# A hybrid encoder step on eight cores: the first two groups rebuilt around TensorE transposes

**Trace summary.** How to read it: one execution, slowest core, us unless ns; L and a number is a source line. 1 busy time by engine, 2 the same in 40 slices (tenths; PEclk the granted TensorE clock), 3 DMA queues, 4 the chain that set the end, 5 groups by cost and what they waited for, 6 DMA issues and landing times.

```text
span 1338.3 us, 21487 instructions; the slowest of 8 cores (1330.1 to 1338.3 us)
## 1 busy us (share of the span) xinstructions
PE 1175.9 (88%) x6786; PEld 549.4 (41%) x6786; DVE 995.0 (74%) x1460; ACT 734.1 (55%) x1261; POOL 770.6 (58%) x564
## 2 busy tenths in 40 slices
PE   2387866899999989999999999999999989999964
PEld 0133323344444434454545444444444444544431
DVE  1465547687878789777778798878778797877785
ACT  2135426356565746565665547474756556564662
POOL 0125403375848576665657575757576565756575
PEclk9589988899999999999999999999999999999976
DMA  9786584635351655244434636244426544433463
GB/s 288 250 251 192 158 252 140 193 119 130 103 149 69 159 168 194 71 155 114 142 95 150 199 101 182 87 115 138 127 82 194 174 173 96 142 68 127 95 203 123
DMA packets 161250, 199.64 MB, mean 149 GB/s; under 512 B 107306, under 2 KB 114474, under 8 KB 160116
## 3 DMA queue, kind: packets, MB, share of 16 engines
q1 hardware_dynamic: 160828, 197.16, 49.2%
q10 hardware_dynamic: 312, 1.10, 0.2%
HBM read 137.35 MB, written 35.45 MB: 129 GB/s over the span
## 4 chain that ended last, share of the span: by engine, by line
PE 37%; issue 21%; DVE 15%; POOL 14%; DMA 8%; ACT 3%; SPq 0%; POOLq 0%; DVEq 0%; ACTq 0%
PE bank L305 37%; POOL QD L1414 5%; POOL KI L1412 4%; DMA WOG<-w_ada 2%; DMA X<-w_adaf 2%; DVE ST L1100 2%; DVE MIXB L1149 2%; DVE E L1139 2%; DVE KT L1148 1%; POOL MIXA L1401 1%; DVE XU L1015 1%; POOL RST L1353 1%; DVE WOG L1049 1%; DVE XU L1007 1%; POOL RSV L1343 1%
## 5 line engine op out<-in xcount | busy, mean ns | idle before, releaser
L305 PE MATMUL bank<-HT,Win 128*128 128x512 bf16 (+1 forms) x2720 | 600.4, 373 | 39.0 <-ACT VH L706 25.6
L305 PEld LDWEIGHTS bank<-HT,Win 128*128 128x128 bf16 x2720 | 249.1, 99 | 323.6 <-issue 59.7
L305 PE MATMUL bank<-Win,HT 128*128 128x512 bf16 (+1 forms) x1048 | 242.5, 385 | 22.0 <-DMA HT<-XU 18.0
L1380 POOL TENSOR_TENSOR SBF<-ST,DEC 128x512 bf16<-128x512 f32 x124 | 205.4, 1661 | 56.2 <-DVE ST L1100 52.9
L1100 DVE SCALAR_TENSOR_TENSOR ST<-ST,DEC,bank 128x128 f32<-128x128 f32 x496 | 138.3, 338 | 35.8 <-PE bank L305 26.9
L1401 POOL TENSOR_TENSOR MIXA<-SG,KI 128x512 bf16<-128x512 f32 (+1 forms) x68 | 99.2, 1461 | 113.8 <-DVE KI L1120 113.8
L1361 POOL TENSOR_TENSOR X<-X,SHF 128x1024 f32<-128x1024 f32 x60 | 158.7, 2654 | 4.1 <-DVE X L1059 4.1
L305 PEld LDWEIGHTS bank<-Win,HT 128*128 128x128 bf16 (+1 forms) x1048 | 101.9, 99 | 140.6 <-issue 31.2
L1412 POOL TENSOR_TENSOR KI<-TH,EI 128x512 bf16<-128x512 f32 x64 | 89.1, 1392 | 108.8 <-ACT EI L752 105.5
L305 PE MATMUL bank<-WOG,MIXA 128*128 128x512 bf16 x512 | 128.6, 390 | 17.0 <-DVE WOG L1049 14.4
L1007 DVE SCALAR_TENSOR_TENSOR XU<-XU,RSTD,GB 128x1024 f32<-128x1024 f32 x64 | 120.7, 1886 | 7.7 <-DMA SHB<-modscr 5.9
(11 more groups left out here) (160 smaller groups left out, 1540.4 us busy)
## 6 DMA issues: line engine op xcount, KB each, us to landing
XU<-xp SPq DMA_DIRECT2D x63, 512.0 KB, 5.4
X<-xp SPq DMA_DIRECT2D x60, 512.0 KB, 6.0
yp<-X SPq DMA_DIRECT2D x60, 512.0 KB, 3.6
X<-w_ada SPq DMA_DIRECT2D x8, 1024.0 KB, 8.3
X<-w_adaf SPq DMA_DIRECT2D x8, 1024.0 KB, 7.5
SG<-w_out SPq DMA_DIRECT2D x14, 512.0 KB, 5.9
X<-w_in SPq DMA_DIRECT2D x6, 1024.0 KB, 14.7
WOG<-w_in SPq DMA_DIRECT2D x5, 1024.0 KB, 15.3
```

The lines of the kernel that those rows point to most:

```text
L305: return nc.tensor.matmul(out, lhsT, rhs, start=start, stop=True, skip_group_check=True)
L1380: nc.gpsimd.tensor_tensor(SBF[:, n, :, :], S[:], dec.unsqueeze(2).broadcast_to([128, 4, 128]), ALU.mult).then_inc(s_sbf.sem, 1)
```

**Timings so far.**

| what | value |
| --- | --- |
| measured time, median of 3 | 1344.6 us (1344.12 to 1345.29) |
| the profiled execution's own time; its span | 1339.92 us; 1338.3 us on the slowest core |
| spans of the eight cores | 1330.1 to 1338.3 us |
| busy over the span: PE, DVE, ACT, POOL | 88%, 74%, 55%, 58% |
| PE busy: 0 to 40, 40 to 70, 70 to 100, 100 to 130 us | 13.05, 11.73, 24.05, 25.64 us |
| PE busy: 130 to 160, 160 to 200, 200 to 240, 320 to 1250 us | 24.05, 27.76, 24.84, 890.75 us |
| granted clock: 0 to 40, 40 to 70, 70 to 100, 320 to 1250 us | 0.89, 0.52, 0.89, 1.00 |
| DMA rate in the 6 us slices from 12 to 43 us | 327 to 344 GB/s |
| moved by DMA, 0 to 245 us | 54.76 MB |
| a chunk of w_adaf in the chain of waits: load, then cast on ACT | 8.60 us, 1.92 us |
| waits of PE for VH (ACT), 245 to 1250 us | 25.6 us in 14 waits |

**Task.**

```python
mod = jax.nn.silu(c) @ w_ada + b_ada                  # w_ada (1024, 3072), one row per sequence
shift, scale, gate = jnp.split(mod, 3, axis=-1)
h = rmsnorm(x, norm_g) * (1.0 + scale[:, None]) + shift[:, None]
z = h @ w_in                                          # w_in (1024, 3584): u v ga q f i gb
v = layernorm(v, ln_v_g, ln_v_b)
a_out = u * (Wm @ v + b_sp) * silu(ga)                # 128-position chunks, 4 groups
o, S_fin = hgrn2_chunkwise(silu(q), 1 - fg, i, log(fg), S0, block)
b_out = rmsnorm(o, gnorm_g) * silu(gb)
x = x + gate[:, None] * (concat(a_out, b_out) @ w_out)
shift_f, scale_f = jnp.split(silu(c) @ w_ada_f + b_ada_f, 2, axis=-1)
y = rmsnorm(x, g_final) * (1.0 + scale_f[:, None]) + shift_f[:, None]
```

**Modification.** Iterations 0 and 1 get orders of their own on all engines. The eight w_ada chunks load ahead of x. The rows of scale and shift are spread to 128 partitions by matmuls with a matrix SEL whose first row is one, and copied by ACT; the DRAM copies stay for the later sequences. The transposes of groups 0 and 1, and of KI of group 0, are matmuls against an identity, copied out by ACT (by DVE for two tiles of group 1). The twelve later chunks use three slots, and their matmuls stand at the places listed in MODF_AT, from the end of iteration 0 on. Loads of w_out and x are reordered, and the w_out products stand inside iteration 1. In every iteration the first final scaling stands ahead of the fourth statistic, and in iterations 5, 9 and 13, which rebuild WOG, its first product too.

```diff
-    slot_of = [n % 5 for n in range(22)] + [n % 2 for n in range(12)]
+    slot_of = [n % 5 for n in range(22)] + [2, 4, 0, 1, 2, 0, 1, 2, 0, 1, 2, 0]
...
         for c in (2, 3, 0, 1):
-            take(pe, ("mod", c), s_gsh, (4, 5, 1, 2)[c])
...
+        pe.wait_ge(s_sel.sem, 1)
+        for m in range(4):
+            b = take(pe, ("bc", m), s_bc, m + 1)
+            pe.wait_ge(s_gsh.sem, (2, 4, 5, 6)[m])
+            mm(b[:, 0:512], SEL[:, :], (GR6, SHR)[m // 2][:, m % 2, :], True).then_inc(s_bcm.sem, 1)
...
+                pe.wait_ge(*((tp_done(g, t)[0].sem, tp_done(g, t)[1]) if g < 2 else (d_ht[t].sem, d_ht[t].done(g))))
...
+    def pe_tp(pe, g, t):
+        for c in range(2):
+            sg, v = tp_done(g, t)
+            b = take(pe, ("tp", g, t, c), sg, v - 1 + c)
+            if c == 0:
+                pe.wait_ge(s_h.sem, s_h.at(g, t))
+            for j in range(4):
+                i = mm(b[:, j * 128:(j + 1) * 128], hx(t)[:, (4 * c + j) * 128:(4 * c + j + 1) * 128], IDN[:, :], j == 0)
+            i.then_inc(s_tp.sem, 1)
+    def pe_ktp(pe):
+        for h in range(4):
+            b = take(pe, ("ktp", h), s_kte, h + 1)
+            pe.wait_ge(s_ki.sem, s_ki.at(0, h))
+            for t in range(4):
+                i = mm(b[:, t * 128:(t + 1) * 128], KI[:, h, t * 128:(t + 1) * 128], IDN[:, :], t == 0)
+            i.then_inc(s_ktp.sem, 1)
...
-            pe.wait_ge(d_kt.sem, d_kt.done(p))
+            pe.wait_ge(s_kte.sem if p == 0 else d_kt.sem, 4 if p == 0 else d_kt.done(p))
...
+    MODF_AT = {(0, "i", 0): 0, (0, "i", 1): 1, (1, "tp", 3): 2, (1, "v", 0): 3, (1, "v", 2): 4, (1, "f", 1): 5,
+               (1, "f", 2): 6, (1, "q", 0): 7, (1, "q", 1): 8, (1, "q", 2): 9, (1, "q", 3): 10, (1, "gb", 0): 11}
...
+        if it < 2:
+            pe_tp(pe, g, 0)
+            pe_tp(pe, g, 1)
+        if it == 1:
+            pe_tp(pe, g, 2)
+            pe_tp(pe, g, 3)
+            pe_modf(pe, it, "tp", 3)
         for t in range(4):
             pe_v(pe, g, t)
+            if it == 0 and t < 2:
+                pe_tp(pe, g, t + 2)
+            pe_modf(pe, it, "v", t)
         for h in range(4):
             pe_fm(pe, g, "f", h, OF, s_f, (s_th, s_th.at(g, h)))
+            if it == 1 and h == 1:
+                pe_ktp(pe)
             if h % 2:
                 pe_ds(pe, p, h - 1)
+            pe_modf(pe, it, "f", h)
...
             if n >= 3:
                 act.wait_ge(s_mod.sem, n - 2)
             nc.scalar.activation(WBA[n % 3], STG[slot_of[n]], AF.Copy)._wait_ge(d_stg[slot_of[n]].sem, stg_in(n)).then_inc(s_caa.sem, 1)
+        for t in range(3):
+            act_sq(act, 0, t)
+        act_bc(act, 0)
+        act_bc(act, 1)
+        act_sq(act, 0, 3)
+        act_bc(act, 2)
+        act_bc(act, 3)
+        act.wait_ge(s_gsh.sem, 6)
+        act.dma_start(out=modscr[:, 3, :].rearrange("b (j c) -> b j c", j=2), in_=GR6).then_inc(d_scr.sem, 16)
+        act.dma_start(out=modscr[:, 4, :].rearrange("b (j c) -> b j c", j=2), in_=SHR).then_inc(d_scr.sem, 16)
         for t in range(4):
-            act_sq(act, 0, t)
...
+    def act_tpe(act, g, t):
+        if g == 1 and t == 0:
...
+        for c in range(2):
+            nc.scalar.activation(HT[:, 4 * c:4 * c + 4, t * 128:(t + 1) * 128], g4(bank_of["tp", g, t, c][:, 0:512]), AF.Copy)._wait_ge(
+                s_tp.sem, 8 * g + 2 * t + c + 1).then_inc(s_tpe.sem, 1)
...
+    def act_bc(act, m):
+        nc.scalar.activation((GB, SHB)[m // 2][:, m % 2 * 512:m % 2 * 512 + 512], bank_of["bc", m][:, 0:512], AF.Copy)._wait_ge(
+            s_bcm.sem, m + 1).then_inc(s_bc.sem, 1)
...
-        dve_cast_w(dve, it, 1)
         for t in range(4):
-            if t >= 2:
-                dve_wout(dve, sq, t - 2)
+            if t == 3:
+                dve_fin(dve, q, 0)
+                dve_wout(dve, sq, 0)
             dve_bn(dve, g, t)
-        dve_fin(dve, q, 0)
+        dve_wout(dve, sq, 1)
         dve_nb(dve, g)
-        dve_cast_w(dve, it, 2)
...
+    def dve_iter0(dve):
+        dve_cast_w(dve, 1)
+        for t in range(4):
+            dve_bn(dve, 0, t)
+        dve_nb(dve, 0)
+        dve_cast_w(dve, 2)
+        dve_cast_w(dve, 3)
+        dve_xm(dve, 1, 0)
+        dve_h(dve, 1, 0)
+        dve_cast_w(dve, 4)
+        dve_xm(dve, 1, 1)
+        dve_h(dve, 1, 1)
+        dve_cast_w(dve, 5)
+        dve_xm(dve, 1, 2)
+        dve_h(dve, 1, 2)
...
+    def dve_iter1(dve):
+        dve_bn(dve, 1, 0)
+        dve_modr(dve, 0)
+        dve_cast_f(dve, 4)
+        for t in (1, 2, 3):
+            dve_bn(dve, 1, t)
+        dve_nb(dve, 1)
+        dve_cast_f(dve, 6)
+        dve_st(dve, 0, 0)
+        dve_st(dve, 0, 1)
+        dve_cast_f(dve, 8)
+        dve_st(dve, 0, 2)
+        dve_st(dve, 0, 3)
+        dve_modr(dve, 1)
+        dve_cast_f(dve, 10)
+        dve_xm(dve, 2, 0)
+        dve_st(dve, 0, 4)
+        dve_h(dve, 2, 0)
+        dve_st(dve, 0, 5)
+        dve_xm(dve, 2, 1)
+        dve_st(dve, 0, 6)
+        dve_h(dve, 2, 1)
...
+        for n in range(2, 5):
+            sp_stage(sp, n)
         sp.dma_start(out=GR6, in_=b_ada[:, 1024:2048].partition_broadcast(6)).then_inc(d_row.sem, 16)
         sp.dma_start(out=SHR, in_=b_ada[:, 0:1024].partition_broadcast(6)).then_inc(d_row.sem, 16)
         sp.dma_start(out=NGR, in_=ng_row.partition_broadcast(6)).then_inc(d_row.sem, 16)
-        for n in range(2, 5):
+        for n in range(5, 8):
             sp_stage(sp, n)
         for t in range(4):
             sp_xn(sp, 0, t)
-        for n in range(5, 13):
+        for n in range(8, 16):
             sp_stage(sp, n)
-        sp_ht(sp, 0)
-        for t in range(3):
-            sp_xn(sp, 1, t)
-        for n in range(13, 20):
+        sp_xn(sp, 1, 1)
+        sp_xn(sp, 1, 2)
+        sp_stage(sp, 16)
+        sp_xn(sp, 1, 0)
+        for n in range(17, 20):
             sp_stage(sp, n)
         sp_xn(sp, 1, 3)
-        for n in range(20, 24):
+        sp_stage(sp, 20)
+        sp_stage(sp, 21)
+        sp.wait_ge(cast_of(18)[0].sem, cast_of(18)[1])
+        sp.wait_ge(s_mod.sem, 8)
+        sp.dma_start(out=MODR[0], in_=b_ada[:, 2048:3072].partition_broadcast(6)).then_inc(d_mrow.sem, 16)
+        sp.dma_start(out=MODR[1], in_=b_adaf[:, 0:1024].partition_broadcast(6)).then_inc(d_mrow.sem, 16)
+        sp.dma_start(out=MODR[2], in_=b_adaf[:, 1024:2048].partition_broadcast(6)).then_inc(d_mrow.sem, 16)
+        sp.dma_start(out=GFIN6, in_=gfin.partition_broadcast(6)).then_inc(d_mrow.sem, 16)
+        for n in range(22, 28):
             sp_stage(sp, n)
-        sp.wait_ge(s_cwp.sem, 7)
-        sp.wait_ge(s_cwd.sem, 7)
-        sp.dma_start(out=MODR[:, 0:1024], in_=b_ada[:, 2048:3072].partition_broadcast(6)).then_inc(d_mrow.sem, 16)
-        sp.dma_start(out=MODR[:, 1024:2048], in_=b_adaf[:, 0:1024].partition_broadcast(6)).then_inc(d_mrow.sem, 16)
-        sp.dma_start(out=MODR[:, 2048:3072], in_=b_adaf[:, 1024:2048].partition_broadcast(6)).then_inc(d_mrow.sem, 16)
-        sp.dma_start(out=GFIN6, in_=gfin.partition_broadcast(6)).then_inc(d_mrow.sem, 16)
-        sp_ht(sp, 1)
-        sp_kt(sp, 0)
-        for t in range(3):
+        sp.wait_ge(s_modr.sem, 2)
+        sp.dma_start(out=modscr[:, 0, :], in_=MODR[0]).then_inc(d_scr.sem, 16)
+        sp_stage(sp, 28)
+        sp_stage(sp, 29)
+        sp.wait_ge(d_scr.sem, 48)
+        sp_gate(sp, 0)
+        sp_stage(sp, 30)
+        for t in (1, 2, 0):
             sp_xn(sp, 2, t)
-        for n in range(24, 30):
+        for n in range(31, 34):
             sp_stage(sp, n)
+        sp.wait_ge(s_modr.sem, 4)
+        sp.dma_start(out=modscr[:, 2, :], in_=MODR[1]).then_inc(d_scr.sem, 16)
+        sp_wout(sp, 0, 0)
+        sp_wout(sp, 0, 1)
+        sp.wait_ge(cast_of(33)[0].sem, cast_of(33)[1])
+        sp_wout(sp, 0, 2)
+        sp_wout(sp, 0, 3)
+        sp.wait_ge(s_modf.sem, 1)
+        sp.dma_start(out=modscr[:, 1, :], in_=MODR[2]).then_inc(d_scr.sem, 16)
         sp_xn(sp, 2, 3)
-        for n in range(30, 34):
-            sp_stage(sp, n)
-        for n in (32, 33):
-            sp.wait_ge(cast_of(n)[0].sem, cast_of(n)[1])
-        sp.wait_ge(s_modr.sem, 4)
-        sp.dma_start(out=modscr[:, 0, :], in_=MODR[:, 0:1024]).then_inc(d_scr.sem, 16)
-        sp.dma_start(out=modscr[:, 2, :], in_=MODR[:, 1024:2048]).then_inc(d_scr.sem, 16)
-        sp.wait_ge(s_modf.sem, 1)
-        sp.dma_start(out=modscr[:, 1, :], in_=MODR[:, 2048:3072]).then_inc(d_scr.sem, 16)
-        sp.wait_ge(d_scr.sem, 80)
-        sp_gate(sp, 0)
-        for k in range(8):
+        for k in range(4, 8):
             sp_wout(sp, 0, k)
         sp_x(sp, 0)
+        sp.wait_ge(d_scr.sem, 80)
         sp.wait_ge(s_wog.sem, 8)
         sp.wait_ge(s_modu.sem, 12)
         sp_fmod(sp, 0)
```

More of the change, by code:

```diff
@@ L233, in build, with ht_read, tp_done @@
     s_xz, s_vf = sig("s_xz"), sig("s_vf")
+    for sg in d_ht:
+        sg.base = [max(0, v - 32) for v in sg.base]
+    d_kt.base = [max(0, v - 16) for v in d_kt.base]
     def live(g):
         return 0 <= g < NGRP
```

(186 more changed lines are left out.)

131 lines of the change are left out of this document (52 added, 79 removed).

**After the run.** Change in run time: +0.32%.

The changed kernel took 1349.84 us in the median of 20 runs (1341.92 to 1392.72), the kernel before 1344.57 us in the median of its own 20. The ratio is 1.0032, with a 95% interval of 1.0019 to 1.0045: slower by about 4 us, where 1278 us was forecast. The profiled execution spans 1340.3 us on its slowest core. In one of the two series of experiments one die ran at a lower granted clock in every run, the kernel before included, so those four kernels are compared by the median span of the other die's four cores.

A forecast was written before the change was run, and what follows sets the result against it. The prediction took the kernel's start to be bound by loads and hand-overs, not TensorE. From 1344.6 us it took off 64 us for the start and 3 us for the steady groups: 1278 us, range 1258 to 1300.

The forecast's parts named there:

- The start of the first group: Iteration 0: w_ada ahead of x and no DRAM round trip let projections start near 47 us instead of 87.
- The first group's end: End of the first group's sections: paced by 1 MB weight chunks, about 28 MB, near 101 us instead of 134.
- The second iteration: Iteration 1: three slots end the chunks near 137 us; taking 86 us, group three starts near 187, not 251.
- The strongest way to the other side: From the first group's end: twelve chunk waits of 6 us eat the 64 us, 1350 us; slower by over 0.2%: 0.04.
- The scaling ahead of the fourth statistic: Steady groups: GpSimd's small operation, no longer overlapped, takes 0.2 us instead of 1.15; 0.5 us per group, about 3 us.

**Why the prediction was wrong.**

**Main cause.** The change was to make the kernel 5% faster and made it 0.3% slower (1 to 2 us at the same granted clock), because the new orders of the first two iterations made the engines wait at two places. In iteration 0 the load queue asked for nothing from 70.4 to 101.0 us: the fourth x tile of group 1 stood ahead of the last two w_in chunks and waited 30.6 us for scalings that stood behind squares behind the gb matmuls, and the casts that TensorE needed stood behind those squares too. In iteration 1 the x of group 2 was asked for only at 162.7 us, and TensorE waited 19.2 us for ScalarE, whose squares of that x stood between the activations. With that x requested earlier, and nothing else altered, the kernel took 1330.1 us against 1344.5 for the kernel before (ratio 0.9886). With the last chunks and casts of iteration 0 moved ahead as well it took 1320.2 us (0.9813). Against the changed kernel's ratio of 1.0032 the first is worth about 20 us, and the two together about 29 us. That holds some clock: in most runs of the changed kernel the slowest core stood at 0.936 to 0.949. By the median span of four cores at a clock above 0.95 the changed kernel has 1336.9 us, and the two have 1324.8 and 1313.7: 12 us and 23 us. So the two places explain why nothing was gained, and 23 to 29 of the 72 us by which the forecast missed. The best kernel is still 42 us above the forecast, and the steps below say which terms were too low.

**The start of the first group: projections from 87 us, to come forward to 47.** Misread at its root. The 96 matmuls that begin at 86.9 us in the kernel before are the sections q, gb and ga, and they had waited 5.3 us for a cast of Win; v had begun at 64.6 us and f at 74.5. Like against like, v moved from 64.6 to about 53.9 us, the operation LNV behind its statistics from 75.7 to 65.0, and f from 74.5 to 69.1. The removal of the DRAM round trip was right in kind: scaling began at about 43 us instead of 58.4. Then the eight scalings and additions of group 0 took until 59.7 us, not the 10 us of their undisturbed durations. Two of the additions took 2.79 us beside GpSimd's casts, instead of 1.22.

**The first group's end: paced by the weight chunks, at 101 us.** This is the step that failed first. Group 1's v started at 138.1 us. The sum took the load queue as always full: 28 MB at 335 GB/s are 84 us, and what fills the rest up to 101 it does not say. For 31 us the queue asked for nothing, as its next load waited on a chain through four engines and the chunks stood behind that load. VectorE stood idle for 22.8 us and TensorE for 6.7 us. With the casts and last chunks put ahead of that chain, group 1's statistic came at 145.5 us instead of 154.1, and the four-core median was 1325.9 us, against 1336.9 for the changed kernel and 1335.8 for the kernel before. Even so the chunks did not set the end: TensorE then ran from 71.3 to 102.5 us without a wait and still had most of u and all of i to do. In the best kernel group 1's v starts at 128.0 us, 27 us later than forecast.

**The second iteration: 86 us, with the last chunks done at 137 us.** The 86 us were taken without a sum. From v of group 1 to v of group 2 it took 127.3 us (138.1 to 265.4), against 119.7 before (133.9 to 253.6), and 116.5 in the best kernel (128.0 to 244.5). The late x accounts for the largest wait, as the earlier request showed. It was not the place of the squares alone. With the squares moved behind the last chunk cast, the TH wait gave way to a 9.3 us wait for the recurrence's ST, since VectorE's scaling of the same x stands ahead of it, and the four-core median was 1335.3 us, only 1.6 below the changed kernel. The matmuls of the last chunks did not end near 137 us: the last two chunks were requested at about 189 us.

**The strongest way to the other side: chunk waits in TensorE's order, 1350 us.** That time was met, but not in the way it said, which is luck. The waits for casts of these chunks were small one by one (3.7 us at most). They did stretch group 1's v: it ran from 138.1 to 153.1 us with two chunk products among its matmuls, where the kernel before had 8.6 us of v without one. How much of the end time this costs was not tried by itself. Of TensorE's waits from 130 to 262 us in the best kernel here, at 1320.2 us, the longest single one is 7.4 us, for WOG. What bounds that rest is open.

**The scaling ahead of the fourth statistic: 0.5 us per group, about 3 us in sum.** Right in mechanism, and low in size. GpSimd's LNV fell from 1.15 to 0.20 us and an ordinary group's period from 70.2 to 69.5 us; group 2 to the samples fell from 998.1 to 992.3 us, so 5.8 us where 3 were forecast. With the old order put back the LNV took 1.15 us again and the four-core median was 1345.4 us, against 1336.9. In the groups that rebuild w_out, LNV still takes 1.09 us: there a w_out product stands behind the statistic. The Trainium skill, in "SBUF — State Buffer", section "SBUF: two separate sides", says that VectorE and GpSimd share one pair of ports as an exclusive lock, held for a whole instruction, when, among other cases, VectorE has two inputs in SBUF and GpSimd reads SBUF. The trace of before agrees: the scaling, which reads the tiles X and GF, ran from 620.25 to 621.51 us, and the LNV beside it from 620.42 to 621.57.

**What to carry to other kernels.**

Before summing a start by bytes over bandwidth, write down for each load what it waits for and what stands behind it in its queue: one load that waited on a compute chain held the later ones for 31 us here, and it is seen as a wait of SyncE. When an engine waits for data that were asked for late, move the request before the consumer: moving the consumer gave 1.6 us and handed the wait to the next engine in line, and moving the request gave 12. Compare times at the same granted clock, core by core, before a loss of 0.3% is explained. And read what a block of matmuls works on before taking its first start as the start of a stage.

**What the hardware showed that was not expected.**

- A 128x4 operation of GpSimd took 1.15 us beside a 1.26 us scaling of VectorE and 0.20 us clear of it. It lay on the path of the groups: 0.7 us less per ordinary group for a change of order.
- VectorE's addition of a 128x1024 row took 1.21 to 1.23 us alone and 2.79 us beside GpSimd's casts of 1.9 to 2.8 us.
- After the 19.2 us wait of TensorE the next eight matmuls of a projection took 2.78 us, and eight at 186.4 us took 1.90 us; the granted clock of the stretch from 160 to 200 us was 0.74, against 0.91 in the kernel before. Here the long wait was paid a second time behind it, by 0.9 us in these eight.
- The four broadcast matmuls in float32, six partitions by 512, kept TensorE from 40.0 to 45.6 us, with short waits between. They are cheap beside the DRAM round trip of 11 us that they replace, but not free.
- In 15 of its 20 runs the changed kernel's slowest core stood at a granted clock of 0.936 to 0.949, and dies at 0.941 to 0.950 took 1343.1 us where dies above 0.95 took 1336.9. Small differences between kernels have to be read beside that.
